# The q/k norm of a projection stage, split by group and moved one block later

**Profile.** How to read it: one execution, slowest core, us unless ns; L and a number is a source line. 1 busy time by engine, 2 the same in 40 slices (tenths; PEclk the granted TensorE clock), 3 DMA queues, 4 the chain that set the end, 5 groups by cost and what they waited for, 6 DMA issues and landing times.

```text
span 8667.7 us, 92494 instructions; the slowest of 8 cores (8586.9 to 8667.7 us)
## 1 busy us (share of the span) xinstructions
PE 5952.7 (69%) x24496; PEld 2793.5 (32%) x24496; DVE 4428.3 (51%) x8200; ACT 3798.0 (44%) x6878; POOL 620.7 (7%) x575
## 2 busy tenths in 40 slices
PE   2998555577777777777445556666666677576878
PEld 1433222234555655555211111111111112233333
DVE  2222222223554554544366666666667673657756
ACT  3233333343333333333244556666667676334333
POOL 0000000001001010001010000000000000101100
PEclk9888777787656566665566778878888889888989
DMA  3332111111000000000211110000000000744543
GB/s 90 79 67 45 27 27 27 28 39 28 19 19 19 23 22 19 19 19 19 57 37 28 28 28 19 19 19 19 19 19 10 19 10 14 103 85 64 83 82 65
DMA packets 609023, 317.26 MB, mean 37 GB/s; under 512 B 563072, under 2 KB 572416, under 8 KB 601216
## 3 DMA queue, kind: packets, MB, share of 16 engines
q1 hardware_dynamic: 351872, 240.37, 9.3%
q0 software_dynamic: 256640, 70.97, 8.5%
HBM read 279.99 MB, written 102.24 MB: 44 GB/s over the span
## 4 chain that ended last, share of the span: by engine, by line
PE 38%; DVE 25%; issue 13%; DMA 10%; ACT 10%; POOL 2%; SPq 1%; DVEq 1%; ACTq 0%; POOLq 0%
PE pb_pm L323 6%; PE pb_pm L500 4%; DMA pc_qkv<-s_gq 4%; DVE pf_cv L1334 4%; DVE pd_score L1020 4%; DVE pd_junk L1067 2%; PE pd_plg L1173 2%; PE pb_pm L516 2%; PE pf_po L1355 2%; DVE pf_cv L1330 2%; PE pd_po L1136 2%; PE pd_psc L1009 2%; PE pc_pA L745 2%; PE pd_plg L1122 1%; DMA pd_iq<-s_iq 1%
## 5 line engine op out<-in xcount | busy, mean ns | idle before, releaser
L1012 ACT ACTIVATE pd_tmp<-pd_psc,pd_tok 128x512 f32<-128x512 f32 (+3 forms) x1152 | 743.4, 649 | 910.2 <-PE pd_psc L1009 699.8
L1136 PE MATMUL pd_po<-pd_pT,pd_vtok 128*128 128x512 bf16 x1056 | 467.6, 443 | 503.5 <-ACT pd_pT L1128 500.5
L1020 DVE SCALAR_TENSOR_TENSOR pd_score<-pd_tmp,pd_tok,pd_score 128x512 f32<-128x512 f32 (+2 forms) x1008 | 721.7, 716 | 179.3 <-ACT pd_tmp L1012 126.0
L1009 PE MATMUL pd_psc<-pd_ikT,pd_iq 64*128 64x512 bf16 (+3 forms) x1152 | 462.9, 427 | 504.7 <-DMA pd_iq<-s_iq 324.9
L1321 PE MATMUL pf_pm<-pf_hnT,pf_w 128*128 128x512 bf16 x2816 | 623.3, 380 | 116.4 <-ACT pf_pre L1325 116.3
L1128 ACT ACTIVATE pd_pT<-pd_plg 128x512 bf16<-128x512 f32 x1056 | 626.3, 595 | 76.1 <-PE pd_plg L1124 75.2
L323 PE MATMUL pb_pm<-uT,pb_w 128*128 128x512 bf16 x2432 | 620.2, 426 | 49.1 <-ACT pb_acc L330 32.6
L1064 ACT ACTIVATE pd_junk<-pd_score,pd_bs 128x128 bf16<-128x128 f32 (+15 forms) x434 | 509.1, 1173 | 212.9 <-DVE pd_bs L1078 161.7
L1067 DVE TENSOR_SCALAR_CACHE_REDUCE pd_junk<-pd_score,pd_bs 128x128 bf16<-128x128 f32 (+15 forms) x448 | 600.0, 1339 | 0.4 <-issue 0.3
L745 PE MATMUL pc_pA<-pc_PA,pc_PB 128*128 128x128 f32 x1280 | 499.2, 425 | 73.0 <-DVE pc_Y L764 60.8
L1122 PE MATMUL pd_plg<-pd_qT,pd_kT 128*128 128x512 bf16 x1056 | 472.0, 447 | 0.7 <-DVE pd_ht L1177 0.5
(11 more groups left out here) (228 smaller groups left out, 10038.4 us busy)
## 6 DMA issues: line engine op xcount, KB each, us to landing
pf_w<-ffn_w_up POOLq DMA_DIRECT2D x176, 256.0 KB, 4.5
s_gq<-pb_yb SPq DMA_DIRECT2D x24, 1024.0 KB, 3.9
pc_qkv<-s_gq SPq DMA_DIRECT2D x192, 128.0 KB, 2.2
pa_xt<-x SPq DMA_DIRECT2D x32, 512.0 KB, 3.9
pd_xt<-x SPq DMA_DIRECT2D x32, 512.0 KB, 4.5
s_h<-pd_ht SPq DMA_DIRECT2D x32, 512.0 KB, 3.1
pf_xn<-s_h SPq DMA_DIRECT2D x32, 512.0 KB, 3.6
pf_ht<-s_h SPq DMA_DIRECT2D x32, 512.0 KB, 4.1
```

Source lines behind the costliest of these rows:

```text
L1009: sc.op("pe", lambda e: e.matmul(psc[pi][:, 0:w], lhsT=iq[p][hs, h // 2, :], rhs=ikT[hs, c0:c0 + w], start=True, stop=True), reads=[r_iq[p ...
L1012: sc.op("act", lambda e: e.activation(out=tmp[ti][:, 0:w], in_=psc[pi][:, 0:w], func=AF.Relu, scale=tok[p][:, 16 + h:17 + h]), reads=[r_to ...
L1020: sc.op("dve", lambda e: e.scalar_tensor_tensor(out=score[:, c0:c0 + w], in0=tmp[ti][:, 0:w], scalar=tok[p][:, 24 + h:25 + h], in1=score[: ...
L1136: e.matmul(po[g][:], lhsT=vtok[:, kb, g * 128:(g + 1) * 128], rhs=pT_[ti][:], start=(kb == 0), stop=(kb == qb))
```

**Timings so far.**

- time, median of 2: 8625.33 us (8622.78 to 8627.87)
- the profiled execution: its time, its span: 8668.88 us, 8667.7 us
- busy: TensorE matmul, VectorE, ScalarE: 69%, 51%, 44% of the span
- mean granted TensorE clock, the slowest core: 0.760
- chain of waits: TensorE, VectorE, issue, DMA, ScalarE: 38%, 25%, 13%, 10%, 10%
- in it: L500 (projection), L516 (convolution): 4%, 2%

**Task.**

```python
u = rmsnorm(h, norm1_g[l])                       # S = 4096 tokens, 1024 channels
proj = jnp.einsum("bsd,de->bse", u, w_in[l])     # 8280 columns
(g_qkv, ...) = jnp.split(proj, offsets, axis=-1) # g_qkv: 3072 = 24 blocks of 128
qkv = jax.nn.silu(causal_dwconv(g_qkv, gdn_conv_w[l]))   # 4 taps
gq, gk, gv = jnp.split(qkv, [1024, 2048], axis=-1)
gq = l2norm(gq.reshape(B, S, 8, 128))            # x * rsqrt(sum(x*x) + EPS), per head
gk = l2norm(gk.reshape(B, S, 8, 128))
...                                              # delta rule, sparse attention, output, ConvGLU
```

**Modification.** The q/k blocks no longer use Silu: a sigmoid is made in a tile `sg` by Exp, Ln and Exp on ScalarE, and VectorE multiplies it with the convolution's PSUM. The norm of block n runs inside the loop over groups of block n + 1, one step per group, with two PSUM tiles `pn` in turn, and its Exp, square and product are of 512 tokens. The store of a q/k block moves to the end of the next block. The v blocks keep Silu.

```diff
--- before.py
+++ after.py
@@ -459,8 +459,11 @@
             sc.op("act", lambda e: e.activation(out=tk[b][:, 24:32], in_=X[:, 64:72], func=AF.Sign),
                   reads=[r_tp[b]], writes=[r_tk[b]])
             sc.dma("sp", c.s_tok[t * 128:(t + 1) * 128, :], tk[b][:], reads=[r_tk[b]], writes=[c.r_tok])
-        pn = ps("pn", [128, 512])
-        r_pn = Reg()
+        pn = [ps("pn%d" % i, [128, 512]) for i in range(2)]
+        r_pn = regs(2)
+        state["pn"] = 0
+        sg = sb("sg", [128, S], F32)
+        r_sgg, r_sqg, r_rng = regs(NG), regs(NG), regs(NG)
         preb = [sb("preb%d" % i, [128, 3 + S], BF16) for i in range(2)]
         r_preb = [regs(NG + 1), regs(NG + 1)]
         diag = [sb("diag%d" % i, [128, 4, 128], BF16) for i in range(2)]
@@ -517,32 +520,48 @@
                                        start=(j == 0), stop=(j == 3))
                     return ins
                 sc.op("pe", mm, reads=[r_diag[b], r_preb[b][g], r_preb[b][g - 1 if g > 0 else NG]], writes=[r_pm[pi]])
+                gs = slice(g * 512, (g + 1) * 512)
                 if isv:
-                    sc.op("act", lambda e: e.activation(out=yb[b][:, g * 512:(g + 1) * 512], in_=pm[pi][:], func=AF.Silu),
+                    sc.op("act", lambda e: e.activation(out=yb[b][:, gs], in_=pm[pi][:], func=AF.Silu),
                           reads=[], writes=[r_yb[b], r_pm[pi]])
                 else:
-                    sc.op("act", lambda e: e.activation(out=a[:, g * 512:(g + 1) * 512], in_=pm[pi][:], func=AF.Silu),
-                          reads=[], writes=[r_accg[b][g], r_pm[pi]])
+                    sc.op("act", lambda e: e.activation(out=sg[:, gs], in_=pm[pi][:], func=AF.Exp, scale=-1.0),
+                          reads=[], writes=[r_sgg[g], r_pm[pi]])
+                    sc.op("act", lambda e: e.activation(out=sg[:, gs], in_=sg[:, gs], func=AF.Ln, bias=1.0),
+                          reads=[], writes=[r_sgg[g]])
+                    sc.op("act", lambda e: e.activation(out=sg[:, gs], in_=sg[:, gs], func=AF.Exp, scale=-1.0),
+                          reads=[], writes=[r_sgg[g]])
+                    sc.op("dve", lambda e: e.tensor_tensor(out=a[:, gs], in0=pm[pi][:], in1=sg[:, gs], op=ALU.mult),
+                          reads=[r_sgg[g]], writes=[r_accg[b][g], r_pm[pi], r_acc[b]])
+
+            def norm_step(pb_, g):
+                ap_ = acc[pb_]
+                gs = slice(g * 512, (g + 1) * 512)
+                ni = state["pn"] % 2
+                state["pn"] += 1
+                sc.op("dve", lambda e: e.tensor_tensor(out=sq[:, gs], in0=ap_[:, gs], in1=ap_[:, gs], op=ALU.mult),
+                      reads=[r_accg[pb_][g]], writes=[r_sqg[g]])
+                sc.op("pe", lambda e: e.matmul(pn[ni][:], lhsT=c.ones_bf[:], rhs=sq[:, gs], start=True, stop=True),
+                      reads=[r_sqg[g], c.r_const], writes=[r_pn[ni]])
+                sc.op("act", lambda e: e.activation(out=rn[:, gs], in_=pn[ni][:], func=AF.Ln, bias=EPS),
+                      reads=[], writes=[r_rng[g], r_pn[ni], r_rn])
+                sc.op("act", lambda e: e.activation(out=rn[:, gs], in_=rn[:, gs], func=AF.Exp, scale=-0.5),
+                      reads=[], writes=[r_rng[g]])
+                sc.op("dve", lambda e: e.tensor_tensor(out=yb[pb_][:, gs], in0=ap_[:, gs], in1=rn[:, gs], op=ALU.mult),
+                      reads=[r_accg[pb_][g], r_rng[g]], writes=[r_yb[pb_]])
+
+            prev_qk = (blk >= 1 and blk - 1 < 16)
             proj(0)
             for g in range(NG):
                 if g + 1 < NG:
                     proj(g + 1)
                 conv(g)
-            if not isv:
-                sc.op("dve", lambda e: e.tensor_tensor(out=sq[:], in0=a[:], in1=a[:], op=ALU.mult),
-                      reads=r_accg[b], writes=[r_sq])
-                for g in range(NG):
-                    sc.op("pe", lambda e: e.matmul(pn[:], lhsT=c.ones_bf[:], rhs=sq[:, g * 512:(g + 1) * 512],
-                                                   start=True, stop=True),
-                          reads=[r_sq, c.r_const], writes=[r_pn])
-                    sc.op("act", lambda e: e.activation(out=rn[:, g * 512:(g + 1) * 512], in_=pn[:],
-                                                        func=AF.Ln, bias=EPS),
-                          reads=[], writes=[r_rn, r_pn])
-                sc.op("act", lambda e: e.activation(out=rn[:], in_=rn[:], func=AF.Exp, scale=-0.5),
-                      reads=[], writes=[r_rn])
-                sc.op("dve", lambda e: e.tensor_tensor(out=yb[b][:], in0=a[:], in1=rn[:], op=ALU.mult),
-                      reads=r_accg[b] + [r_rn], writes=[r_yb[b]])
-            sc.dma("sp", c.s_gq[blk], yb[b][:], reads=[r_yb[b]], writes=[c.r_gq[blk]])
+                if prev_qk:
+                    norm_step(1 - b, g)
+            if prev_qk:
+                sc.dma("sp", c.s_gq[blk - 1], yb[1 - b][:], reads=[r_yb[1 - b]], writes=[c.r_gq[blk - 1]])
+            if isv:
+                sc.dma("sp", c.s_gq[blk], yb[b][:], reads=[r_yb[b]], writes=[c.r_gq[blk]])
             want = ((blk + 1) * NT) // 24
             while tok_next["t"] < want:
                 tok_tile(tok_next["t"])
```

**Effect.** The kernel now needs 3.3% more time.

| | before | after |
|---|---|---|
| time, median | 8668.26 us (10 runs) | 8980.44 us (11 runs) |
| ratio, with its 95% interval | | 1.0332 (1.0276 to 1.0389) |
| the profiled execution: its time, its span | 8668.88, 8667.7 us | 8881.2, 8880.0 us |
| mean granted TensorE clock, by core | 0.757 to 0.767 | 0.767 to 0.770 |
| the changed stage, by core | 1140.8 to 1144.2 us | 1404.1 to 1421.2 us |

What follows compares the result with a forecast made beforehand. It took the q/k blocks to be bound by a dependence chain across TensorE, ScalarE and VectorE. Eight turns (63 us) plus token tiles (9) make 72 us a block; fifteen blocks add 262 us: 8885 us, range 8740 to 9060.

Steps and rivals of the forecast that it cites:

- What makes the loss: Loop of the q/k blocks: ones-matmul, square, product and three ScalarE passes form a chain, so nothing overlaps from group to group.
- The length of a turn: One group of the q/k loop: 6.7 us at full clock, 9.5 us at half clock, 7.9 us taken as middle.
- A block: Each q/k block of the projection stage: eight turns 63 us plus token tiles about 9, 72 us instead of 54.6.
- The clock: TensorE in the q/k loop: idle over half of each turn, so between clock 1.00 and 0.50; middle taken, 7.9 us.
- The first block against the first v block: Ends of the q/k sequence: the first block, without a norm, gains about what the first v block loses to alternating tables.
- The sum: Whole kernel: fifteen q/k blocks cost 15 x 17.5 = 262 us more, giving 8885 us.
- Its way to end not slower: Clock stays full in the q/k loop, a turn takes 6.7 us, time about 8745 us; faster 0.05, within 2% 0.20.

**Why the prediction was right.**

- **What makes the loss: right.** The prediction said that the new order of the instructions would join TensorE, ScalarE and VectorE into one chain: the ones-matmul of a group (the norm's matmul with a matrix of ones) stands in TensorE's queue ahead of the next projection and waits for a square; the square stands on VectorE behind the sigmoid's product; the product waits for three ScalarE passes on the convolution that TensorE has just finished. The trace after shows this chain link by link, and all of TensorE's idle time in the fifteen blocks that carry a norm beside a q/k convolution is the wait for the square (458.7 us) and the token tiles' wait (76.4 us). The main cause is shown by one moved instruction: with the square issued ahead of the product the stage took 1076 us, against 1404 on the same core after the change and 1141 before, and the kernel 0.989 of the time before (0.979 to 0.999). That was the same work in another order.
- **Why an operand that is ready does not help.** The square's input was a block old, and the projection behind the ones-matmul was ready too. Both stood behind an instruction that was not. The Trainium skill, "TensorE: Matmul & The Clock Gate", section "Step-by-step: what each phase is for", states of TensorE that the matmuls keep their program order and only weight loads are pulled ahead. The trace agrees: eight ready projection matmuls stood behind a lone ones-matmul for 3.75 us.
- **The length of a turn: right.** For one turn, from one ones-matmul to the next, it forecast 6.7 us at full clock, 9.5 us at half clock and 7.9 us as the middle. Measured were 6.7 to 6.8 us, up to 9.7 us, and a mean of (1274.48 - 1227.96)/6 = 7.75 us over the six full turns of the block shown; over the ninety full turns of all fifteen blocks it is 8.1 us. That the middle came so close is in part luck: no row said how the turns would divide between the two clocks. The product and the square were sized at 1.3 us together and took 0.69 + 0.68.
- **A block: right.** It forecast 72 us in place of 54.6. The last product of the first block started at 844.8 us and that of the sixteenth at 1937.8: 1093.0/15 = 72.9 us. Of that, the seven steps from ones-matmul to ones-matmul within a block take 54.2 us on the mean (forecast: 7 x 7.9 = 55.3), and the step to the next block, with its token tiles, 18.7 us (forecast: 7.9 + 9 = 16.9).
- **The clock: right, and it is about a third of the loss.** It held that TensorE, idle for over half of each turn, would spend part of the time at half clock. It was idle 3.8 us of a turn of 6.7 us, and 4.0 us of a turn of 9.7 us, which is under half. The granted clock was 0.50 in some windows and 1.00 in others, 0.75 on the mean. For the same matmuls TensorE's busy time in the stage grew by 100.8 us of the 279.9 us lost on core 3; the other 179.1 us are idle time. Twelve unused matmuls in every wait raised the clock to 0.96 and shortened the stage from 1404 to 1279 us on core 0. That gain of 125 us is more than the clock's share, since the kernel before had matmuls at half clock too (0.72 on the mean of its q/k blocks). The same page of the Trainium skill, section "HAM oscillation — how this bites in real kernels", tells of short bursts of matmuls between waits that keep falling back to the low clock; the trace shows that pattern with waits for another engine in place of a DMA.
- **The first block against the first v block.** It took these to cancel. On core 3 fifteen blocks at 72.9 - 54.6 = 18.3 us make 274 us, and the stage lost 280 us there, so what is left over is small. The two were not measured apart.
- **The sum.** It forecast 260 us more than the time before that it had (8625.33 us), or a ratio of 1.030; measured was 1.0332 (1.0276 to 1.0389). Its way to end not slower, a clock that stays full (8745 us, or 1.014), did not come by itself; with the clock nearly full through the added matmuls the kernel took 1.0086 of the time before (1.0025 to 1.0148).
- **What it did not say:** that the two halves of the change are mild apart. The deferred norm with Silu kept, and the new sigmoid with the old norm tail, each lengthened the stage by 34 us; together they cost 263 to 280 us. This chain exists only when the product that waits for ScalarE and the square that TensorE waits for share VectorE's queue in that order. A shorter one is left without it: TensorE still waited 259 us for squares with the deferred norm and Silu, and 190 us with the square moved, because the square stands behind the normalizing product of the group before it.

**What to carry to other kernels.**

When work of an earlier block is woven into a loop, write down for each engine the order of its queue, and ask of every ready instruction which unready one stands ahead of it; issue the ready one first. A chain that visits each engine once per turn leaves all of them idle in turn, and on TensorE the idle time cost a second time here, through the clock. Added work per engine says little here: the same work cost 3.3% in one order and saved about 1% (0.979 to 0.999 of the time before) in another.

**What the runs showed of the hardware that was not expected.**

Ahead of the changed stage, where projections run without a gap, some pairs of cores were granted a lower clock than the rest. In the run before, cores 0 and 1 had 0.81 where cores 2 to 7 had 1.00, and came to the changed stage at 855 to 857 us instead of 787 to 794. Core 0, then core 3 of that execution:

```profile
250.00:400.00 150.00, 150.00 (x573) 62.12 (x571) 33.91 (x39) 38.59 (x41) 9.52 (x9) 0.81 0.34 79
```

```profile
250.00:400.00 150.00, 150.00 (x697) 68.01 (x696) 45.09 (x50) 42.75 (x48) 11.71 (x11) 1.00 0.40 97
```

TensorE was busy throughout on both, with a matmul every 0.26 us on one and every 0.215 us on the other. It was cores 0 and 1 in this run, none in the run after, two pairs (2 and 3, 4 and 5) with the square moved, with the deferred norm alone and with the added matmuls, and one pair (2 and 3) with the new sigmoid alone. Such a core came to the stage 55 to 100 us later. The code ahead of the stage is the same in all these kernels, so stage lengths of cores that had 1.00 told them apart better than whole times did. What picks the pairs stays open.

Filling a wait with useless matmuls made the changed kernel faster: its stage went from 1404 to 1279 us on core 0 with 1536 matmuls more.
